# Sample rows of a streaming encoder layer: fp32 score and value products become one-pass products of parts and remainders, with a smaller weight ring

## What was changed

The sample queries (`qs`), keys, probabilities (`p_s`) and values each get a rounded part and a remainder. Queries and probabilities carry both side by side as 128 stationary columns, so that each product with the rounded keys (values) and each with their remainders gives 128 output rows, of which the upper 64 hold the share of the remainder. For the scores ScalarE copies these upper rows out and VectorE adds them; for the values `diag` and `pick` are doubled, so that the last product adds both. ScalarE makes the rounded keys and values, GpSimd the remainders in place. The scores stand after tile 9 instead of tile 10. The ring of raw weight tiles has six first loads and then five slots instead of nine, and the freed room holds the new tiles. The host's doubled `diag` and `pick` are not in the diff shown.

```diff
@@ -62,13 +62,14 @@
 TILES = IN_TILES + MIX_TILES + FB + KB * DOWN_SUBS
-IN_SLOTS, IN_LO_SLOTS, RAW_SLOTS, W_SLOTS = 3, 9, 4, 6
+IN_SLOTS, IN_FIRST, IN_LO_SLOTS, RAW_SLOTS, W_SLOTS = 3, 6, 5, 4, 6
 IN_BANK = [(i + 3) % 4 for i in range(IN_TILES)]
-IN_LO_SLOT = [i % IN_LO_SLOTS for i in range(IN_TILES)]
+IN_LO_SLOT = [i if i < IN_FIRST else (i - IN_FIRST) % IN_LO_SLOTS for i in range(IN_TILES)]
 Y_TURNED = 5
...
 FIRST_UP = 4
+VS_LATE = 2
...
@@ -202,18 +203,27 @@
         in_hi = r.take("in_hi", [P, IN_SLOTS, KB, P], F32R)
-        in_at = [at_raw, at_raw + TILE] + [r.at + i * TILE for i in range(3)] + [r.at + 5 * TILE + i * TILE for i in range(4)]
+        in_at = [at_raw, at_raw + TILE] + [r.at + i * TILE for i in range(3)] + [r.at + 5 * TILE]
         in_raw = [Region(a, TILE).take(f"in_raw{i}", [P, KB, P]) for i, a in enumerate(in_at)]
...
         nck_s = r.take("nck_s", [SQ, SK])
-        diag = r.take("diag_s", [SQ, AD])
+        diag = r.take("diag_s", [2 * SQ, AD])
         mask_s = r.take("mask_s_s", [SQ, DEC])
-        pick = r.take("pick_s", [SQ, OWN_S])
+        pick = r.take("pick_s", [2 * SQ, OWN_S])
         rms_o = r.take("rms_o", [P, NX])
-        p_s = r.take("p_s", [P, 1 + CB, SQ])
+        assert r.at <= at_small + 2 * TILE
         r.at = at_small + 2 * TILE
+        at_kh = r.at + TILE
+        keys_s_hi = Region(at_kh, size_ks).take("keys_s_hi", [P, PAIRS, SK], F32R)
+        vh_at = [at_kh, at_kh + AD * 4, r.at, r.at + AD * 4, at_kh + size_ks]
+        vals_s_hi = [Region(a, AD * 4).take(f"vals_s_hi{i}", [P, AD], F32R) for i, a in enumerate(vh_at)]
+        late = Region(at_kh + VS_LATE * AD * 4, size_ks - VS_LATE * AD * 4)
+        p_s = late.take("p_s", [P, 1 + CB, 2, SQ], F32R)
+        s_rest = late.take("s_rest", [SQ, SK])
+        keys_s_lo = Region(at_ks, size_ks).take("keys_s_lo", [P, PAIRS, SK], F32R)
+        vals_s_lo = Region(at_vs, size_vs).take("vals_s_lo", [P, 1 + CB, AD], F32R)
         m_hi, m_lo = (r.take(n, [P, KB, N], F32R) for n in ("m_hi", "m_lo"))
@@ -223,7 +233,7 @@
         qz_lo, qz_hi = (r.take(n, [P, HEADS, NP_], F32R) for n in ("qz_lo", "qz_hi"))
-        qs = r.take("qs", [P, PAIRS, SQ])
+        qs = r.take("qs", [P, PAIRS, 2, SQ], F32R)
         at_mask = r.at
...
@@ -249,6 +258,7 @@
         o_t = r.take("o_t", [P, NP_])
+        fold = r.take("fold_s", [P, HD])
         r.at = at_h + 1664
@@ -394,24 +404,23 @@
                     sp.wait_ge(sem("cache_k_turned"), CB)
-                elif i < IN_LO_SLOTS:
+                elif i < IN_FIRST:
                     sp.wait_ge(sem("kv_multiplied"), RT + 1)
...
-            for i in range(IN_LO_SLOTS):
+            for i in range(IN_FIRST):
                 load_in(i)
...
             sp.dma_start(lf[:, RT + 1:, :], cache_f_d.rearrange("(c p) h -> p c h", p=P)).then_inc(sem("cache_f_loaded"), 16)
-            for i in range(IN_LO_SLOTS, IN_TILES):
+            for i in range(IN_FIRST, IN_TILES):
                 load_in(i)
-                if i == IN_LO_SLOTS:
+                if i == IN_FIRST:
                     sp.dma_start(mask[:, :], mask_d).then_inc(sem("mask_loaded"), 16)
-                    sp.dma_start(fold[:, :], fold_d).then_inc(sem("fold_loaded"), 16)
                     sp.dma_start(g_attn[:, :], gattn_d.to_broadcast([P, AD])).then_inc(sem("g_attn_loaded"), 16)
@@ -429,6 +438,7 @@
                     sp.wait_ge(sem("in_multiplied"), IN_TILES)
+                    sp.dma_start(fold[:, :], fold_d).then_inc(sem("fold_loaded"), 16)
                 if h == 2:
@@ -491,14 +501,29 @@
             pool.wait_ge(sem("q_blank"), 2)
-            pool.memset(qs[:, :, :], 0.0).then_inc(sem("q_blank"), 1)
+            pool.memset(qs[:, :, :, :].bitcast(F32), 0.0).then_inc(sem("q_blank"), 1)
             pool.wait_ge(sem("kn_stored"), 16 * (GROUPS + 1))
...
             pool.wait_ge(sem("q_blank"), 3)
-            pool.memset(vals_s[DEC:P, 0, :], 0.0).then_inc(sem("v_blank"), 1)
+
+            def sample_key_rest(half):
+                pairs = slice(half * PAIRS // 2, (half + 1) * PAIRS // 2)
+                pool.wait_ge(sem("s_hi"), half + 1)
+                pool.tensor_tensor(keys_s_lo[:, pairs, :], keys_s[:, pairs, :], keys_s_hi[:, pairs, :].bitcast(F32), ALU.subtract).then_inc(sem("s_lo"), 1)
+
+            def sample_value_rest(c):
+                n = DEC if c == 0 else P
+                pool.wait_ge(sem("s_hi"), 2 + (c - VS_LATE) % (1 + CB) + 1)
+                pool.tensor_tensor(vals_s_lo[0:n, c, :], vals_s[0:n, c, :], vals_s_hi[c][0:n, :].bitcast(F32), ALU.subtract).then_inc(sem("s_lo"), 1)
+
+            for half in range(2):
+                sample_key_rest(half)
+            pool.wait_ge(sem("rows_stored"), 16 * (GROUPS + 1))
             pool.wait_ge(sem("lf_done"), 2)
...
             pool.dma_start(fs_out, lf[0:OWN_S, RT, :]).then_inc(sem("rows_stored"), 16)
+            for c in range(VS_LATE, 1 + CB):
+                sample_value_rest(c)
             pool.wait_ge(sem("ncum_out"), 2)
@@ -509,7 +534,7 @@
             pool.wait_ge(sem("sample_consts"), 16 * 3)
-            pool.wait_ge(sem("v_blank"), 1)
+            pool.wait_ge(sem("s_lo"), 3 + CB - VS_LATE)
             pool.tensor_tensor(nck_s[:, 0:DEC], nck_s[:, 0:DEC], mask_s[:, :], ALU.add).then_inc(sem("s_masked"), 1)
@@ -525,6 +550,10 @@
             pool.wait_ge(sem("s_masked"), 1)
+            sample_value_rest(0)
+            pool.wait_ge(sem("s_lo"), 4 + CB - VS_LATE)
+            sample_value_rest(1)
+            pool.wait_ge(sem("s_lo"), 3 + CB)
             for c in range(4):
@@ -673,10 +702,29 @@
             for i in range(IN_TILES):
+                if i in (3, 4):
+                    pairs = slice((i - 3) * PAIRS // 2, (i - 2) * PAIRS // 2)
+                    act.wait_ge(sem("key_out"), RT + 1)
+                    act.wait_ge(sem("cache_k_out"), CB)
+                    act.activation(keys_s_hi[:, pairs, :], keys_s[:, pairs, :], ACT.Copy).then_inc(sem("s_hi"), 1)
+                if i in (7, 11):
+                    act.wait_ge(sem("cache_v_loaded"), 16)
+                    for c in ((2, 3, 4) if i < 11 else (0, 1)):
+                        n = DEC if c == 0 else P
+                        if i == 11:
+                            act.wait_ge(sem("s_scored"), 2)
+                            act.wait_ge(sem("v_done"), 2 * (RT + 1))
+                        if i == 7:
+                            act.wait_ge(sem("in_multiplied"), IN_FIRST)
+                        act.activation(vals_s_hi[c][0:n, :], vals_s[0:n, c, :], ACT.Copy).then_inc(sem("s_hi"), 1)
+                if i == 10:
+                    for half in range(2):
+                        act.wait_ge(sem("s_scored"), 2)
+                        act.activation(s_rest[:, half * SK // 2:(half + 1) * SK // 2], bank[5 + half][SQ:2 * SQ, 0:SK // 2], ACT.Copy).then_inc(sem("s_rest_taken"), 1)
                 if i == 13:
                     act.wait_ge(sem("s_turned"), 1)
-                    act.activation(p_s[0:DEC, 0, :], AUX[0:DEC, 0:SQ], ACT.Copy).then_inc(sem("s_turned_out"), 1)
-                    act.activation(p_s[:, 1:, :], AUX[:, SQ:(1 + CB) * SQ].rearrange("p (b c) -> p b c", c=SQ), ACT.Copy).then_inc(sem("s_turned_out"), 1)
+                    act.activation(p_s[0:DEC, 0, 0, :], AUX[0:DEC, 0:SQ], ACT.Copy).then_inc(sem("s_turned_out"), 1)
+                    act.activation(p_s[:, 1:, 0, :], AUX[:, SQ:(1 + CB) * SQ].rearrange("p (b c) -> p b c", c=SQ), ACT.Copy).then_inc(sem("s_turned_out"), 1)
                 if i == 8:
@@ -716,7 +764,7 @@
                 if h == 0:
-                    act.wait_ge(sem("in_multiplied"), IN_LO_SLOTS + 2)
+                    act.wait_ge(sem("in_multiplied"), IN_FIRST + IN_LO_SLOTS + 2)
                     act.wait_ge(sem("key_out"), RT + 1)
@@ -967,7 +1015,12 @@
                                              ALU.mult, ALU.subtract).then_inc(sem("q_lo_done"), 1)
-                    dve.tensor_scalar(qs[part, p, head * OWN_S:(head + 1) * OWN_S], b[part, XS + 2:NX], HD ** -0.5, None, ALU.mult).then_inc(sem("q_lo_done"), 1)
+                    at = slice(head * OWN_S, (head + 1) * OWN_S)
+                    dve.tensor_scalar(qs[part, p, 0, at], b[part, XS + 2:NX], HD ** -0.5, None, ALU.mult).then_inc(sem("qs_hi_done"), 1)
+                for head in (2 * p, 2 * p + 1):
+                    part, at = head_half(head), slice(head * OWN_S, (head + 1) * OWN_S)
+                    dve.wait_ge(sem("qs_hi_done"), head + 1)
+                    dve.scalar_tensor_tensor(qs[part, p, 1, at], b[part, XS + 2:NX], HD ** -0.5, qs[part, p, 0, at].bitcast(F32), ALU.mult, ALU.subtract).then_inc(sem("q_lo_done"), 1)
@@ -1049,18 +1102,24 @@
                         cols = slice(half * SK // 2, (half + 1) * SK // 2)
-                        dve.wait_ge(sem("s_scored"), half + 1)
+                        dve.wait_ge(sem("s_rest_taken"), half + 1)
```

(40 more changed lines are left out.)

## The computation

```python
z = rms(x, g_pre_mix) @ w_in          # q | k | v | f | B | C | u, fp32, D_MODEL 1024
logf = log_sigmoid(f + b_f)
# fox_sample: 64 new rows, keys = 512 cached + 64 new, 8 heads x 64
k_all = concatenate([past_k, k]); v_all = concatenate([past_v, v])
c = cumsum(concatenate([past_logf, logf]), axis=1)
s = einsum('bqhd,bkhd->bhqk', q, k_all) * 64 ** -0.5
s = where(pos_k <= pos_q, s + c[query] - c[key], -1e30)
o = einsum('bhqk,bkhd->bqhd', softmax(s), v_all)
# fox_prompt: the same within the 2048 new rows
mix = concatenate([rms(o, g_attn_out), rms(B * conv3(C * u), g_conv_out)]) @ w_o
x = x + rms(mix, g_post_mix)
x = x + rms(relu(rms(x, g_pre_mlp) @ w_up) ** 2 @ w_down, g_post_mlp)
```

## The kernel as it stood

| what | value |
|---|---|
| time, median of 3 (lowest, highest) | 610.17 us (609.07, 610.9) |
| the profiled execution's own time, and its span | 609.38 us, 607.6 us |
| spans of the eight cores | 605.4 to 607.6 us |
| mean granted TensorE clock of the cores | 0.989 to 0.994 |
| TensorE, VectorE, ScalarE, GpSimd busy | 95%, 51%, 51%, 17% of the span |
| in the slices of 15.2 us that cover 197 to 273 us, busy tenths: TensorE | 9, 9, 9, 8, 9 |
| the same slices: VectorE | 7, 9, 5, 3, 6 |
| the same slices: ScalarE | 1, 9, 5, 4, 5 |
| the same slices: GpSimd | 0, 2, 0, 1, 3 |
| chain of waits over the span | TensorE 78%, VectorE 9%, GpSimd 4%, ScalarE 4% |

### Profiler output for the unedited kernel

How to read it: one execution, slowest core, us unless ns; L and a number is a source line. 1 busy time by engine, 2 the same in 40 slices (tenths; PEclk the granted TensorE clock), 3 DMA queues, 4 the chain that set the end, 5 groups by cost and what they waited for, 6 DMA issues and landing times.

```text
span 607.6 us, 10126 instructions; the slowest of 8 cores (605.4 to 607.6 us)
## 1 busy us (share of the span) xinstructions
PE 580.0 (95%) x4047; PEld 553.7 (91%) x4047; DVE 309.5 (51%) x610; ACT 308.5 (51%) x535; POOL 102.0 (17%) x103
## 2 busy tenths in 40 slices
PE   7999999999999989998799997999999999999996
PEld 7989999999999989876587886999999999999995
DVE  4435231121112079536788897658876664443413
ACT  4642522242233195454678878644976564433512
POOL 0030000000000020132866851322000000000000
PEclk8999999999999999999799998999999999999999
DMA  8962234124221287103322307842775566566402
GB/s 238 307 238 81 70 121 175 70 78 128 90 61 61 69 287 259 51 13 127 139 71 79 131 23 211 252 141 71 199 249 176 179 183 196 146 207 192 151 1 71
DMA packets 25718, 84.93 MB, mean 140 GB/s; under 512 B 4932, under 2 KB 6116, under 8 KB 24392
## 3 DMA queue, kind: packets, MB, share of 16 engines
q1 hardware_dynamic: 24616, 82.83, 43.9%
q0 software_dynamic: 768, 1.18, 0.7%
q10 hardware_dynamic: 288, 0.27, 0.1%
HBM read 82.01 MB, written 2.26 MB: 139 GB/s over the span
## 4 chain that ended last, share of the span: by engine, by line
PE 78%; DVE 9%; POOL 4%; ACT 4%; issue 2%; DMA 1%; SPq 0%; DVEq 0%; POOLq 0%; ACTq 0%
PE bank L1455 32%; PE bank L1223 31%; PE bank L1304 7%; POOL v_hl L525 2%; POOL k_hl L521 2%; DVE p_hl L1089 2%; DMA par_c<-par 1%; PE bank L1235 1%; DVE v_hl L1070 1%; DVE w_lo L1097 1%; PE bank L1370 1%; PE bank L1350 1%; DVE hm_lo L1178 1%; PE bank L1336 1%; ACT p_hl L759 1%
## 5 line engine op out<-in xcount | busy, mean ns | idle before, releaser
L1097 DVE TENSOR_TENSOR w_lo<-raw,w_hi 128x1024 fp32r<-128x1024 f32 x68 | 83.0, 1234 | 50.7 <-ACT w_hi L747 50.5
L1223 PE MATMUL bank<-wkv_hi,xt_hi 128*128 128x344 f32 x408 | 88.4, 325 | 4.5 <-DVE wkv_lo L890 3.2
L1223 PE MATMUL bank<-wkv_lo,xt_hi 128*128 128x344 f32 x408 | 87.0, 322 | 0.0
L1223 PE MATMUL bank<-wkv_hi,xt_lo 128*128 128x344 f32 x384 | 81.4, 320 | 0.0
L747 ACT ACTIVATE w_hi<-raw 128x1024 fp32r<-128x1024 f32 x68 | 70.8, 1053 | 18.8 <-PE bank L1455 16.1
L886 DVE TENSOR_TENSOR xt_lo<-xt_s,xt_hi 128x1024 fp32r<-128x1024 f32 x16 | 19.6, 1226 | 110.8 <-ACT xt_hi L574 110.8
L1223 PEld LDWEIGHTS bank<-wkv_hi,xt_hi 128*128 128x128 f32 x408 | 68.4, 190 | 4.9 <-DVE wkv_lo L890 3.4
L574 ACT ACTIVATE xt_hi<-xt_s 128x1024 fp32r<-128x1024 f32 (+1 forms) x17 | 17.5, 1032 | 107.5 <-PE bank L1223 104.3
L1223 PEld LDWEIGHTS bank<-wkv_lo,xt_hi 128*128 128x128 f32 x408 | 69.3, 190 | 0.0
L1223 PEld LDWEIGHTS bank<-wkv_hi,xt_lo 128*128 128x128 f32 x384 | 64.4, 189 | 0.0
L521 POOL TENSOR_TENSOR k_hl<-keys,k_hl 64x512 fp32r<-64x512 f32 x32 | 41.1, 1299 | 38.7 <-ACT k_hl L723 38.1
(11 more groups left out here) (257 smaller groups left out, 1060.5 us busy)
## 6 DMA issues: line engine op xcount, KB each, us to landing
raw<-wt SPq DMA_DIRECT2D x68, 512.0 KB, 4.6
xt_s<-xt SPq DMA_DIRECT2D x16, 512.0 KB, 4.8
xn_s<-xn SPq DMA_DIRECT2D x16, 512.0 KB, 3.7
in_raw<-wt SPq DMA_DIRECT2D x16, 512.0 KB, 6.7
wkv_raw<-wkv SPq DMA_DIRECT2D x8, 516.0 KB, 13.0
score_a<-ncum_scratch SPq DMA_DIRECT2D x3, 1024.0 KB, 5.0
score_b<-ncum_scratch SPq DMA_DIRECT2D x3, 1024.0 KB, 5.9
score_c<-ncum_scratch SPq DMA_DIRECT2D x2, 1024.0 KB, 5.3
```

Source lines behind the costliest of these rows:

```text
L1097: dve.tensor_tensor(w_lo[e % W_SLOTS][:, :, :], raw_tile(e)[:, :, :], w_hi[e % W_SLOTS][:, :, :].bitcast(F32), ALU.subtract).then_inc(sem( ...
L1223: mm = pe.matmul(b[c][:, 0:WP], x[:, s, k, :], w[:, k, c * WP:(c + 1) * WP], start=(k == 0 and a == 0), stop=(k == KB - 1 and a == len(pas ...
```

## A guess before measuring

TensorE was taken to bound the kernel where the change acts: sample products at 4.65 us instead of 8.6 us, 3.95 us less, added work counted as nothing, less a little for tighter waits, gave 606.4 us, range 604.4 to 609.2 us.

## On the chip

New time over old: 1.0073, so slower.

The changed kernel took 614.87 us (median; lowest 613.78) against 610.07 us (609.07 to 610.90) before: a ratio of 1.0073, 95% interval 1.0051 to 1.0096. The forecast was 606.4 us.

A forecast was written before the change was run, and what follows sets the result against it.

The forecast's parts named there:

- TensorE bounds the stretch, and its products get cheaper: From 250 us the chain runs through TensorE's products; one-pass sample score and value products take 4.65 us instead of 8.6 us.
- What follows starts from TensorE's products: Scores of head 0 and 1 and the wait at 284 to 300 us should move forward with TensorE's products.
- I count nothing for: Added ScalarE casts (about 6 us), GpSimd subtractions (about 11 us) and small VectorE ones cost nothing, being made well ahead.
- The smaller ring: Tile 14's load waits for tile 9; sample rows' sums land near 255 us, hidden with some 2 us to spare.
- the sum: Sample score and value products save 3.95 us on TensorE's chain, less a little for tighter waits; added work counts nothing.
- stays behind the rounding of tile 14: The sample rows' exponential still follows tile 14's rounding, which waits for tile 11 as before; no cost counted.
- The strongest way to the other side: Sample rows' sums land at some 263 us, TensorE idles 5 to 6 us ahead of scores, exponential and transposes: about 612 us.

## Afterwards

### Why the prediction was wrong

Here "the stretch" is the time from the rounding of weight tile 0 to the first score product of the prompt, read on every core. It took 68.1 us before (68.6 us on one core) and 70.4 to 74.3 us after.

- **TensorE bounds the stretch, and its products get cheaper: right.** The one-pass products cost 2.12 and 2.73 us instead of 4.02 and 4.58 us: 3.75 us less, where 3.95 us had been forecast.
- **What follows starts from TensorE's products: right.** From the first prompt score at 280 us (286 us after) on, the two profiles of the slowest cores run in parallel, 5.6 us apart.
- **"I count nothing for" the casts on ScalarE and the subtractions on GpSimd and VectorE: this step failed.** The work was near its estimate on ScalarE (5.8 us) and above it on GpSimd (14.2 us where about 11 us had been counted), but its size is not the point. It was put at nothing because GpSimd was nearly idle and VectorE about half busy. The table of the kernel before gives VectorE's tenths one slice off (in the slices that cover 197 to 273 us they are 0, 7, 9, 5, 3): between 228 and 243 us VectorE was busy for 13.6 of 15 us. There it had weight tile 5's remainder ready at 232.93 us, 0.05 us before TensorE took it.
- **The main cause of the slower time: VectorE was made late in this place, and two things each suffice for it.** The first is GpSimd's new subtraction of the sample keys. It held VectorE's forget-log instruction for its whole length, 2.64 us instead of 0.29 us, and TensorE then waited 2.3 to 2.5 us at tile 5. With this left and the constants' loads moved behind weight tile 10, the kernel took 614.24 us (ratio 1.0085) and the stretch 70.3 to 72.4 us.
- **The smaller ring, the second: looked at in the wrong place.** The prediction followed only the load of the sample rows' sums and tile 14. These were in time: the sums were masked at 262.2 us, and VectorE came for them at 265.1 us. The cost was at tiles 7 and 8, whose loads now stand behind the constants. The ring alone made the kernel before take 615.55 us (ratio 1.0068), and with the constants moved behind tile 10 it took 609.26 us (0.9996). The late tiles made VectorE late with the forget sums, and TensorE waited up to 3.7 us.
- **The two do not add.** Each alone costs about what the change costs, for both delay the same in-order chain of VectorE. With only the subtractions of the keys left out the changed kernel still took 615.17 us. With both removed the stretch was back at 67.7 to 68.1 us on all eight cores, and one execution took 607.39 us.
- **The clock was not in the sum.** On the slowest core the granted clock was 0.79 in 235 to 240 us and 0.52 in 240 to 245 us after the 2.5 us wait, 1.00 before. Of 5.7 us lost up to tile 8, 2.5 us are the wait, and nearly all of the remaining 3.2 us stand in work at 1.2 GHz. The Trainium skill, page "TensorE: Matmul & The Clock Gate", section "What's actually happening", says that the array's clock is halved when TensorE has been idle. The profiles agree in that 1.2 GHz comes behind a wait, but not after each: cores 5 and 6 of the changed kernel had waits of 2.3 and 2.4 us and kept 1.00 from 225 to 265 us. Their stretch took 70.4 us, that of the others 72.4 us and more, so the lower clock cost about 2 us where it came.
- **The exponential "stays behind the rounding of tile 14": also missed, and a large part of why removing both hold-ups wins almost nothing.** VectorE's two additions of the score remainders took 1.54 and 1.04 us beside GpSimd's subtractions of the values (264.6 to 267.8 us), where an instruction of VectorE with 282 columns took 0.45 us; by that as much as 1.7 us is the same hold-up (an estimate). TensorE waited 2.0 us instead of 0.2 us ahead of the transposes. It also waited 1.1 us ahead of the value products, for VectorE's new remainders of the probabilities. In the changed kernel these two waits take 2.9 us of the 3.75 us that the products save. No run removed the subtractions of the values, so how much of them is GpSimd's is not shown.
- **The strongest way to the other side** gave about 612 us for the case that the sample rows' sums land late. That is near the measured time, but by luck: the sums were not late.

### What to carry to other kernels

A busy share over a long slice says nothing of slack at one place. Before giving an engine or its neighbour work, compare the end of its instruction with the start of the consumer (232.93 and 232.98 us here); a wait of zero on the consumer shows no slack. GpSimd work beside VectorE's instructions with two inputs in SBUF can be charged to VectorE: here such an instruction ended 0.14 us after GpSimd's, 2.35 us late. When a ring of buffers shrinks, read the load queue in order and ask which loads fall behind which large constants; here a one-line move of constants took the ring's whole cost away. When cores start a stretch up to 3 us apart, compare the stretch core by core and not only the spans.

### What was not expected of the hardware

- VectorE's hold-up depends on where its inputs lie. While GpSimd's second subtraction ran (236.13 to 239.22 us), VectorE's query remainders with one input from PSUM took 0.42 and 0.43 us as before, while the next weight remainders, with both inputs in SBUF, took 3.24 us for two instead of 2.36 us. Two inputs are not always needed: with the keys' subtractions made later, an instruction that multiplies one SBUF tile by a column of constants took 1.41 us instead of 0.36 us beside GpSimd's subtraction of the values.
- One cause can hide another completely: leaving out GpSimd's two subtractions of the keys (2.65 and 3.09 us) moved the time by nothing (614.87 and 615.17 us), because a wait of 0.7 to 4.4 us for the forget sums stood right behind, 2.3 us and more of it on six cores.
- What a short wait costs depends on the clock behind it. With the smaller ring alone, a core that waited 3.7 us and then had a granted clock of 0.93 and 0.73 in two windows of 5 us lost 5.7 us in the stretch; a core that waited 2.6 us and kept 1.00 lost 2.8 us.
